# A hybrid encoder layer on eight cores: staircase first loads, cross attention beside the first q/k projection, one-pass merge, DMA issues held back

### What is the reference?

```python
x = x + 0.5 * swiglu(rmsnorm(x, norm_ffn1), w_ffn1_in, w_ffn1_out)
h = rmsnorm(x, norm_mix)
aq, ak, av, mq, mk, mv, mo, mif, cq, gts = split(h @ w_in)
y_att = dilated_attention(rope(rmsnorm(aq)) / 8, rope(rmsnorm(ak)), av)      # 24 heads of 64, 3 groups
y_ml  = mLSTM forward + backward over silu(conv(mq, mk)), mv, gates mif; rmsnorm; * sigmoid(mo)
ck, cv = split(rmsnorm(mem, norm_mem) @ w_mem_kv)
y_cx  = softmax(rmsnorm(cq) / sqrt(128) @ rmsnorm(ck).T) @ cv                # 4 heads of 128, 256 keys
g = sigmoid(gts + mix_gate_b)                                                # 3 x 1024 channels
merged = g[0] * (y_att @ w_br_att) + g[1] * (y_ml @ w_br_ml) + g[2] * (y_cx @ w_br_cx)
x = x + merged @ w_out
x = x + 0.5 * swiglu(rmsnorm(x, norm_ffn2), w_ffn2_in, w_ffn2_out)
x = rmsnorm(x, norm_final)
```

### Which lines change?

- At the start of the first sequence, x and the first seven weight blocks are issued in turns (x0, w0, w1, x1, w2, ...), each transfer waiting for the third one before it, and the gate/up matmuls are recorded as soon as a block of x and a weight block are there, one token block at a time.
- The cross attention's preparation (memory norm, keys, values) is interleaved with the last head of the mLSTM, its 16 iterations with `proj_steps(0)`; its output goes to DRAM. It uses PSUM banks 0 to 3 and lies in the space of x, where the second attention buffer set also lies. The last attention core stands alone in the program, and its output for the fourth pair stays in SBUF.
- The merge takes one weight for all four token blocks, branches in the order mLSTM, cross attention, attention; half of the weight loads fall away. Its first PSUM pairs are 4/5 and 6/7. The reload of x is spread over it.
- The scheduler does not issue a DMA that stands more than 1000 records ahead of the TensorE's place in the program; some of its cost figures are changed too.

```diff
             for e in self.ENGS:
                 if ready[e]:
                     s = avail[e]
+                    t = ready[e][0]
+                    if t[2].dma and min(t[0], t[2].seq) > prog + self.look:
+                        if late is None or t[0] < late[2]:
+                            late = (s, e, t[0])
+                        if not future[e]:
+                            continue
+                        s = max(s, future[e][0][0])
+                        if future[e][0][2].dma and min(future[e][0][2].prio, future[e][0][2].seq) > prog + self.look:
+                            continue
...
+            if e == "pe" and r.prio == r.seq and r.seq > prog:
+                prog = r.seq
...
-        def load_x(b):
-            for tb in range(4):
-                for k2 in range(4):
-                    r_ = S.dma(out=xT[:, tb, 2 * k2:2 * k2 + 2, :], in_=x_d[b, tb, :, 2 * k2:2 * k2 + 2, :])
-                xl.append(r_)
+        def load_x(b, tb, paced=False):
+            for k2 in range(4):
+                xl.append(S.dma(out=xT[:, tb, 2 * k2:2 * k2 + 2, :], in_=x_d[b, tb, :, 2 * k2:2 * k2 + 2, :],
+                                after=xl[-3] if paced and len(xl) > 3 else None))
...
+            def up(jj, wb, c0, nb, b0, b1):
+                for n in range(nb):
+                    for gu, bb in ((0, b0), (1, b1)):
+                        for kc in range(8):
+                            S.pe.matmul(out=bank(bb + n), lhsT=wb[:, gu, kc, :], rhs=hT[:, kc, c0 + n * 512:c0 + (n + 1) * 512],
+                                        start=(kc == 0), stop=(kc == 7))
+                sg = sgrot.next()[:, 0:nb * 512]
+                S.act.activation(out=sg, in_=banks(b0, nb), func=AF.Silu)
+                S.dve.tensor_tensor(out=act[:, jj, c0:c0 + nb * 512], in0=banks(b1, nb), in1=sg, op=ALU.mult)
+
+            j0 = 0
+            if first:
+                j0 = 7
+                wbs = {}
+                have = []
+                seq_ = ["x0", "w0", "w1", "x1", "w2", "w3", "x2", "w4", "w5", "x3", "w6"]
+                BP = Rot([0, 2, 4])
+                for it in seq_:
+                    i = int(it[1])
+                    if it[0] == "x":
+                        load_x(0, i, True)
+                        S.bias = -200
+                        norm_tb(V_NF1, i)
+                        S.bias = 0
+                        have.append(i)
+                        todo = [(i, q) for q in sorted(wbs)]
+                    else:
+                        wb = wrot.next()
+                        xl.append(S.dma(out=wb[:, 0], in_=wa_d[i], queue="pool", after=xl[-3]))
+                        xl.append(S.dma(out=wb[:, 1], in_=wa_d[22 + i], queue="pool", after=xl[-3]))
+                        wbs[i] = wb
+                        todo = [(q, i) for q in have]
+                    for tb, q in todo:
+                        bb = BP.next()
+                        up(q, wbs[q], tb * 512, 1, bb, bb + 1)
...
+                    if j < j0:
+                        continue
...
+        nm = regions(RN)
+        ya3 = nm(BF16, [SEQ])
+        yc01 = nm(BF16, [4, 1024])
...
+            ym01 = new(BF16, [4, 1024])
+            ya2 = new(BF16, [SEQ])
+            cT = new(BF16, [8, SEQ])
+            wgr = Rot([new(BF16, [8, 128]) for _ in range(5)])
+            wbr = Rot([new(BF16, [4, 128]) for _ in range(5)])
+            grot = Rot([new(F32, [512]) for _ in range(4)])
+            wo = [new(BF16, [8, 128]) for _ in range(8)]
+            newx = regions((RX[0] + 32768, RX[1]))
+            ym23, yc23 = newx(BF16, [4, 1024]), newx(BF16, [4, 1024])
+            newx = regions((RX[0] + 55296, RX[1]))
+            ya0, ya1 = newx(BF16, [SEQ]), newx(BF16, [SEQ])
+            ya = [ya0, ya1, ya2, ya3]
+            yp = {1: [ym01, ym23], 2: [yc01, yc23]}
+            PR = Rot([4, 6, 0, 2])
             OB = Rot([6, 0, 1, 2, 3, 4, 5])
...
+            def yv(bi, kc, n):
+                if bi == 0:
+                    return ya[kc][:, n * 512:(n + 1) * 512]
+                return yp[bi][n // 2][:, kc, (n % 2) * 512:(n % 2 + 1) * 512]
+
+            BO = (1, 2, 0)
+            load_yp(1, 0)
+            load_yp(2, 0)
+            for q in range(3):
+                S.dma(out=ya[q], in_=ysp_d[0][q])
+            for d in range(8):
+                wbs, wgs = [], []
+                for bi in BO:
+                    wg = wgr.next()
+                    S.dma(out=wg, in_=wst_d[36 + bi * 8 + d], queue="pool")
+                    wgs.append(wg)
+                    wb = wbr.next()
+                    S.dma(out=wb, in_=wbr_d[bi, d], queue="pool")
+                    wbs.append(wb)
+                S.dma(out=wo[d], in_=wout_d[d], queue="pool")
+                if d == 0:
+                    load_yp(1, 1)
+                    load_yp(2, 1)
+                if 2 <= d < 6:
+                    lastmm = [r for r in S.recs[-60:] if r.eng == "pe"][-1]
+                    for q in (2 * d - 4, 2 * d - 3):
+                        S.dma(out=xT[:, q // 4, 2 * (q % 4):2 * (q % 4) + 2], in_=xsp_d[q // 4][:, 2 * (q % 4):2 * (q % 4) + 2],
+                              after=lastmm)
+                for n in range(4):
+                    t0 = n * 512
+                    prods = []
+                    for bq, bi in enumerate(BO):
+                        b0 = PR.next()
...
+                            S.pe.matmul(out=bank(b0 + 1), lhsT=wgs[bq][:, kc, :], rhs=hT[:, kc, t0:t0 + 512],
...
+                        for kc in range(4):
+                            S.pe.matmul(out=bank(b0), lhsT=wbs[bq][:, kc, :], rhs=yv(bi, kc, n), start=(kc == 0), stop=(kc == 3))
+                        g = grot.next()
+                        S.act.activation(out=g, in_=bank(b0 + 1), func=AF.Sigmoid, bias=vcol(V_GB + bi * 8 + d), scale=1.0)
+                        S.dve.tensor_tensor(out=g, in0=bank(b0), in1=g, op=ALU.mult)
+                        prods.append(g)
+                        if bq == 1:
+                            S.dve.tensor_tensor(out=prods[0], in0=prods[0], in1=prods[1], op=ALU.add)
+                    S.dve.tensor_tensor(out=cT[:, d, n * 512:(n + 1) * 512], in0=prods[0], in1=prods[2], op=ALU.add)
+            for tb in (2, 3):
+                for k2 in range(4):
+                    S.dma(out=xT[:, tb, 2 * k2:2 * k2 + 2], in_=xsp_d[tb][:, 2 * k2:2 * k2 + 2])
...
+            nw, nz = regions((RX[0], RX[0] + 24576)), regions((RX[0] + 25088, RX[0] + 55296))
+            memt = nz(F32, [2, D])
+            wcv = nz(BF16, [8, 512])
+            memn = nz(BF16, [2, D])
+            memnT = nz(BF16, [8, 256])
+            ckT = nz(BF16, [4, 256])
...
+            PX = Rot([0, 1])
...
+            prep = [pa] + [lambda kt=kt: pb(kt) for kt in range(2)] + [lambda hd=hd: pc(hd) for hd in range(4)]
+            prep += [lambda kt=kt: pd(kt) for kt in range(2)]
...
+            PR_, PC = Rot([0, 1]), Rot([2, 3])
...
+                yt = ytr.next()
+                S.dve.tensor_tensor(out=yt, in0=bank(bn), in1=rinv_, op=ALU.mult)
+                S.dma(out=ysp_d[2][hd][:, tb * 512:(tb + 1) * 512], in_=yt)
...
+                        yt = ytr.next() if p < 3 else ya3[:, w_ * 512:(w_ + 1) * 512]
...
-            for f in proj_steps(0):
-                f()
+            init(sets[0])
+            interleave(proj_steps(0), cxs)
+            init(sets[1])
...
+            prep, cxs = cross_branch(b)
             for hd in range(4):
-                interleave(stage2(hd), stage1(hd + 1) if hd < 3 else [])
+                interleave(stage2(hd), stage1(hd + 1) if hd < 3 else prep)
+            return cxs
 
...
-            S.bias = -300 if b else 0
-            load_x(b)
-            if b == 0:
-                S.dma(out=cmat, in_=cmat_d)
-            for tb in range(4):
-                norm_tb(V_NF1, tb)
-            S.bias = 0
-            if b == 0:
-                S.dma(out=amask, in_=amask_d, queue="pool")
+            if b:
+                S.bias = -300
+                for tb in range(4):
+                    load_x(b, tb)
+                for tb in range(4):
+                    norm_tb(V_NF1, tb)
+                S.bias = 0
...
-            mlstm_branch(b)
-            last = attention_branch(b)
-            ycx, mk, cxs = cross_branch(b)
-            interleave(last, cxs)
-            for tb in range(4):
-                S.dma(out=xT[:, tb], in_=xsp_d[tb])
-            merge_out(ycx, lambda tb: norm_tb(V_NF2, tb))
-            A.top = mk
+            for f in attention_branch(b, mlstm_branch(b)):
+                f()
+            S.shared = 0.0
```

More of the change, by code:

```diff
@@ L59 @@
     __slots__ = ("eng", "name", "kwargs", "deps", "succ", "nd", "inc", "dma", "dsem", "dval", "seq", "cnt", "pre",
-                 "cost", "lat", "aset", "prio", "rt", "know", "pos", "start")
+                 "cost", "lat", "aset", "prio", "rt", "know", "pos", "start", "fin")
     def __init__(self, eng, name, kwargs, dma):
@@ L141, in __init__ @@
         self.bias = 0
```

(114 more changed lines are left out.)

22 lines of the change are left out of this document (7 added, 15 removed).

### What did one profiled run look like?

The page is one execution under the profiler, slowest core; times in us unless marked ns, Lnnn a source line. Parts: engine busy times, 40 slices in busy tenths (PEclk is TensorE's granted clock), DMA queues, the critical chain, the costliest instruction groups (busy, mean ns, idle before and its releaser), DMA issues.

```text
span 4260.1 us, 64831 instructions; the slowest of 8 cores (4241.0 to 4260.1 us)
## 1 busy us (share of the span) xinstructions
PE 3914.4 (92%) x23860; PEld 1944.2 (46%) x23860; DVE 1823.9 (43%) x2673; ACT 1405.5 (33%) x2299; POOL 957.7 (22%) x1080
## 2 busy tenths in 40 slices
PE   6999999878887999999989999997888879999998
PEld 2444466534452444444434444664444434444444
DVE  3121435668852454121341214466787524431214
ACT  2101243257675232101231012433666742321012
POOL 2000123455531211000111001234555111110000
PEclk9999999999998999999999999999999989999999
DMA  7222421423235544222443214214222444442222
GB/s 149 39 32 31 114 37 38 113 37 53 56 69 126 94 59 69 40 38 37 108 101 53 32 26 121 40 35 109 41 54 53 105 100 82 67 68 38 33 31 86
DMA packets 234098, 278.33 MB, mean 65 GB/s; under 512 B 112704, under 2 KB 158016, under 8 KB 230464
## 3 DMA queue, kind: packets, MB, share of 16 engines
q0 software_dynamic: 78912, 145.92, 23.2%
q1 hardware_dynamic: 154880, 128.28, 10.5%
HBM read 352.92 MB, written 54.53 MB: 96 GB/s over the span
## 4 chain that ended last, share of the span: by engine, by line
PE 85%; ACT 4%; DVE 4%; DMA 3%; issue 3%; SPq 1%; POOL 0%; DVEq 0%; ACTq 0%; POOLq 0%
PE ps L441 85%; ACT arena L441 4%; DVE arena L441 4%; SPq L441 1%; DMA arena<-x 1%; DMA scr_y<-arena 1%; DMA arena<-wst 1%; DMA scr_v<-arena 1%; DMA arena<-wbr 0%; POOL arena L441 0%; DMA arena<-w2a 0%; ACT L441 0%; DVEq L440 0%; ACTq L440 0%; POOLq L458 0%
## 5 line engine op out<-in xcount | busy, mean ns | idle before, releaser
L441 PE MATMUL ps<-arena 128*128 128x512 bf16 (+5 forms) x23860 | 3914.4, 324 | 335.6 <-DVE arena L441 156.9
L441 PEld LDWEIGHTS ps<-arena 128*128 128x128 bf16 x23860 | 1944.2, 100 | 2305.4 <-issue 577.2
L441 ACT ACTIVATE arena<-ps 128x512 bf16<-128x512 f32 (+7 forms) x1332 | 817.6, 644 | 1985.6 <-PE ps L441 1945.1
L441 DVE TENSOR_TENSOR arena<-ps,arena 128x512 f32<-128x512 f32 (+3 forms) x922 | 714.6, 785 | 1599.0 <-PE ps L441 1446.3
L441 POOL TENSOR_TENSOR arena<-arena 128x512 bf16<-128x512 f32 (+5 forms) x528 | 664.2, 1272 | 986.4 <-DVE arena L441 684.6
L441 DVE SCALAR_TENSOR_TENSOR arena<-ps,arena 128x512 f32<-128x512 f32 (+2 forms) x488 | 344.5, 711 | 466.6 <-PE ps L441 381.4
L441 ACT ACTIVATE arena<-arena 128x512 f32<-128x512 f32 (+6 forms) x590 | 353.3, 608 | 337.6 <-DVE arena L441 226.6
L441 DVE TENSOR_TENSOR arena<-arena 128x512 bf16<-128x512 bf16 (+5 forms) x556 | 422.0, 772 | 95.8 <-ACT arena L441 72.7
L441 ACT ACTIVATE arena<-ps,arena 128x512 f32<-128x512 f32 (+3 forms) x320 | 204.8, 658 | 416.8 <-PE ps L441 396.2
L441 DVE SCALAR_TENSOR_TENSOR arena<-arena 128x512 bf16<-128x512 f32 (+2 forms) x296 | 214.2, 789 | 83.3 <-ACT arena L441 69.3
L441 POOL DMA_DIRECT2D arena<-wst x168 | 93.0, 554 | 559.6 <-PE ps L441 559.2
(11 more groups left out here) (16 smaller groups left out, 48.6 us busy)
## 6 DMA issues: line engine op xcount, KB each, us to landing
arena<-wst POOLq DMA_DIRECT2D x168, 256.0 KB, 4.1
arena<-w1a POOLq DMA_DIRECT2D x88, 256.0 KB, 4.7
arena<-w2a POOLq DMA_DIRECT2D x88, 256.0 KB, 4.6
arena<-x SPq DMA_DIRECT2D x32, 512.0 KB, 12.8
scr_x<-arena SPq DMA_DIRECT2D x8, 2048.0 KB, 8.1
arena<-scr_x SPq DMA_DIRECT2D x8, 2048.0 KB, 11.0
out<-arena SPq DMA_DIRECT2D x32, 512.0 KB, 2.8
scr_v<-arena SPq DMA_DIRECT2D x24, 512.0 KB, 3.6
```

Of the source, the lines that this page charges most:

```text
L441: ins = getattr(eng, rec.name)(**rec.kwargs)
```

### How fast was the old version?

| what | value |
|---|---|
| time, median of 3 runs (lowest, highest) | 4281.51 us (4269.13, 4711.96) |
| the profiled execution, its own time | 4261.62 us |
| its span on the slowest core | 4260.1 us (cores 4241.0 to 4260.1) |
| PE busy | 3914.4 us, 92% |
| VectorE (DVE) busy | 1823.9 us, 43% |
| ScalarE (ACT) busy | 1405.5 us, 33% |
| GpSimd (POOL) busy | 957.7 us, 22% |
| chain that ended last | PE 85%, ACT 4%, DVE 4%, DMA 3%, issue 3% |
| mean granted TensorE clock | 0.976 |

### Faster or slower?

Faster: a run takes 4.9% less time than it did.

The kernel with the change takes 4065.09 us, 4065.53 us in a second execution, against 4269.13 and 4281.51 us before; the ratio is 0.9509, with a 95% interval of 0.945 to 0.9568.

What follows compares the result with a forecast made beforehand. The prediction took TensorE to set the time. It summed 25 us at the start and about 40 us per sequence (80 in all) to 105 us off 4275: 4170 us, range 4095 to 4255.

Steps and rivals of the forecast that it cites:

- how much loss there was to recover: 800 to 900 and 1300 to 1400 us: 30 and 26 us of TensorE idle plus 16 us of slow clock, 72 us per sequence.
- 30 us of expected new losses: Per sequence: about 15 us idle with cross attention beside the projection, some 15 us from the last core alone.
- the forecast's own 15 us of loss: Last attention core, now alone: adds some 15 us of idle and slow clock.
- Cross attention beside the projection: Projection and cross attention side by side, cross tail gone: ScalarE becomes the limit, idle of about 15 us remains.
- ScalarE's term: Cross attention beside projection: 184 activations times 0.594 us, 109 us plus gaps, against 104 us of TensorE work.
- The last core alone: Last attention core: adds some 15 us of idle and slow clock, only little filled by the merge's first matmuls.
- a term put at nothing: Merge: already runs at 50.00 of 50 us, so halving its weight loads gives nothing directly.
- Start: Kernel start: x and weights in turns get 25 us of the work done by 57 us; minus 25 us, once.
- Held-back DMA issues: Scheduler's limit on early DMA issues: counted as zero.

### Why the direction was right and the gain nearly twice as large

The forecast was 105 us less (25 at the start, 40 in each sequence) to 4170 us; the span fell by 196.6 us, to 4063.5 us. TensorE bounds the kernel in both, and the mechanism was the one forecast, TensorE's idle time and slow clock: for the same 23860 matmuls on core 1 its idle time fell from 345.7 to 208.8 us, and its busy time from 3914.4 to 3854.2 us as the mean granted clock rose from 0.976 to 0.989. The size was wrong, and with it the steps below.

**Main cause.** The cross attention no longer runs beside and behind the last attention core as a tail before the merge. With its place alone put back (its preparation, buffers and PSUM banks with it), the changed kernel took 4197.2 us instead of 4063.5, +133.7 us, of which up to 27 us may be a DRAM round trip of that experiment. The second part is the merge's new form: with the merge of before in the changed kernel it took 4132.1 us, +68.6 us. The old first loads cost 6.1 us, taking off the issue limit nothing that shows. Summed, these are 208.4 us, or 181 without the round trip, against 196.6; the parts are not independent, and the scheduler's changed cost figures were not tested by themselves.

**The step that failed: how much loss there was to recover.** The forecast added up TensorE's idle time and slow clock in two stretches, 800 to 900 and 1300 to 1400 us, 72 us, and then took 30 us of expected new losses off that sum, which left about 40 a sequence. But the change rearranges everything from the rope load (the start of attention) to the merge. Four stages of the first sequence on core 1, before and after: the first q/k projection (alone before, with the cross attention after); the cores interleaved with the next projections, up to the last v load; the projection of the fourth pair; and the last core up to the merge's dense run (with the cross attention before, with the merge's first matmuls after). The columns are PE, PEld, DVE, ACT, POOL busy, clock, DMA share, GB/s:

```profile
811.20:900.00 88.80, 58.50 (x262) 25.80 (x260) 46.03 (x61) 38.02 (x71) 40.69 (x34) 0.90 0.36 80
900.00:1108.70 208.70, 176.09 (x1515) 97.77 (x1515) 169.50 (x225) 142.12 (x263) 116.14 (x91) 0.97 0.30 54
1108.70:1200.00 91.30, 76.81 (x677) 43.15 (x676) 73.08 (x100) 63.87 (x122) 48.96 (x38) 0.96 0.20 45
1200.00:1358.00 158.00, 114.97 (x884) 59.81 (x881) 60.06 (x100) 110.31 (x216) 25.04 (x31) 0.88 0.48 111
```
```profile
792.40:920.00 127.60, 102.56 (x450) 43.63 (x450) 61.75 (x86) 85.57 (x165) 47.19 (x44) 0.93 0.37 76
920.00:1113.70 193.70, 169.76 (x1534) 96.50 (x1532) 173.94 (x228) 149.82 (x278) 108.84 (x84) 0.99 0.33 59
1113.70:1205.00 91.30, 79.55 (x696) 44.91 (x696) 83.16 (x104) 67.42 (x123) 54.69 (x43) 0.96 0.30 63
1205.00:1281.00 76.00, 66.12 (x707) 40.49 (x703) 43.22 (x76) 58.33 (x93) 25.25 (x28) 0.96 0.60 124
```

Before, TensorE was idle for 30.3, 32.6, 14.5 and 43.0 us in these four, 120 us; after, for 25.0, 23.9, 11.8 and 9.9 us, 71 us. The last stage, from the last core to the merge's dense run, fell from 158 us at clock 0.88 to 76 us at 0.96. By lengths the stages add up: the first two together grew by 23.8 us, the last two together fell by 82.0 (the border between these two, 1200 and 1205 us, is set by eye), and the time behind it up to the last weight load of feed-forward 2 fell by 33.9: 92.1 us in the first sequence, and 82.3 in the second. Over this whole stretch TensorE's idle time fell from 125.2 to 70.8 us and its busy time by 37.7 us, through the higher clock and 62 matmuls fewer: the preparation of the cross attention now runs beside the mLSTM, whose stretch holds 63 matmuls more and is 3.9 us shorter (353.9 to 350.0). So the 72 us were too small a start. With figures that only the trace after gives (33 us of core work, 24 us more up to the last v load) and the forecast's own 15 us of loss, the last stage's 158 us would have made 158 - 33 - 15 - 24 = 86 us per sequence.

**Cross attention beside the projection: it fits, but ScalarE is not the limit.** The stretch from the rope load to the last v load grew by only 23.8 us (297.5 to 321.3), although 240 matmuls of 0.215 us, 51.6 us of work, had moved into it (207 more are counted between the two marks); idle time fell from 62.9 to 49.0 us there and the clock rose. The forecast put ScalarE's work at 109 us against 104 of TensorE (480 matmuls of 0.215 us are 103) and so made ScalarE the limit, with 15 us of idle. Idle measured 25.0 of the first 127.6 us, but 17.0 of that fall before 835 us (granted clock 0.80 up to there), where the chain of waits stands at the sync engine's queue and a store:

```profile
793.28 12.68 SPq L464
806.05 5.14 DMA scr_y<-arena
```

From 835 to 920 us TensorE is busy for 76.9 and ScalarE for 69.9 of 85 us, and TensorE holds 67% of the chain, ScalarE 13%. ScalarE's term was too large: its 132 instructions took 0.53 us each there, since consecutive ones overlap, and not the 0.594 of one alone. How much of the start of this stage could still be won was not tested.

**The last core alone: too pessimistic.** It was forecast to lose 15 us and to be only little filled by the merge. TensorE was idle for 9.9 us in that stage, and the merge got far enough in it that the time from its dense run to the last weight load fell from 699.8 to 665.9 us, by 33.9 us. Yet with the merge's matmuls held until the core was done, the kernel took only 15.8 us longer, 8 per sequence: the core then ended 13 us earlier. Most of the gain is that the core no longer has the cross attention beside it, not that it has the merge.

**The merge: a term put at nothing.** The forecast read the merge's full stretches of 50.00 of 50 us and concluded that halving its weight loads gives nothing directly; of the merge's start it said nothing. Before, x was reloaded from 1281 us on, under the cross tail, and the merge's dense run began at 1358. With the tail gone and the merge of before put back (+68.6 us), TensorE was busy for only 17.3 of the 40 us around the merge's start on core 2 (1260 to 1300 us), against 39.6 in the changed kernel: a store of the attention's output needed 22.64 us to land in DRAM behind 6 MB of x on the same queue, and the last store and its reload waited for it. With x reloaded later the time fell by 17.1 us only: three weight loads on the chain of waits now landed after 11 to 12.5 us instead of 4 (10.7 us of TensorE's busy time lost between 1300 and 1400 us in the first sequence), and the last core stayed unfilled by the merge (10.3 us lost between 1200 and 1280). What the halved loads are worth alone was not tested. The Trainium skill, "DMA: Bandwidth & Descriptors", section "Queues, rings and completion order", states that the sync engine's queue is one ring on each of the 16 DMA engines, and that an engine serving several queues takes turns between them by packet. The traces are in keeping with both: the store landed 22.64 us after its issue, behind the earlier loads of its queue, and the weights of the other queue were slowed to 11 to 12.5 us, not stopped; the turns themselves no run shows.

**Start: too large.** 25 us more work done by 57 us were forecast; TensorE was busy for 34.0 instead of 16.1 us by then, and the first store of x comes 14.9 us earlier. With the old order of first loads the kernel took only 6.1 us longer. Of the 14.9 us, 7 come without the new order (with the old order and late attention masks the dense run began at 48.30 and not 56.97 us), most likely because the masks no longer load ahead of x, and the head start shrinks on the way. What the forecast left out are the norms between the first gate/up units: Ln and Exp for a norm and Silu for a unit alternate on ScalarE, and two table loads of 1.28 us with the activations behind them stand in the chain.

**Held-back DMA issues: right.** They were counted as zero; without the limit, cores 4 to 7 took 4056.7 to 4061.7 us, against 4051.8 to 4061.8 for the same cores of the changed kernel.

### What carries over to other kernels?

When work moves from one stage to another, compare lengths of whole stages before and after (work plus loss in each), over all that is rearranged; idle time in the two worst windows covers only part of what can be won. A chain of short steps that wait for another engine belongs beside work that fills TensorE's waits (90% busy beside the projection here), and not in a tail where nothing else can run (50 to 57 matmuls in 20 us there, where 94 fit). When a tail goes, look at the transfers that it hid: what was off the path behind it may stand at the next stage's start.

### What did the runs show of the hardware?

A switch of ScalarE's function set costs little more than the load itself. ScalarE's instructions in order of time in the changed kernel, core 1, where the sigmoid of the merge falls between the exponentials of the core:

```profile
1230.03 1.11 ACT L464 ACTIVATE arena<-ps 128x512 bf16<-128x512 f32 x2 [1.81 <-PE ps L464]
1231.26 1.28 ACT L464 ACT_TABLE_LOAD   x1
1232.56 0.69 ACT L464 ACTIVATE arena<-ps,arena 128x512 f32<-128x512 f32 x1
1233.27 1.28 ACT L464 ACT_TABLE_LOAD   x1
```

From the end of the activation at 1231.14 to the start of the next at 1232.56 are 1.42 us. The Trainium skill, "ScalarE: Activation LUTs", section "What ACT_TABLE_LOAD costs", gives 1283 ns for the load, which the trace shows as well, and about 1380 ns of drain besides, which does not appear here.
